# Turning and scattering of expert gates placed one panel sooner in a two-layer PEER decoder

## The edit

The four constants that place the turnings, the turning back and the scattering all become one smaller. Scattering thus has 14 panels for its 16 groups, where it had 13. VectorE's decoding takes up the low parts of panels 6 to 12, where it took 6 to 13; the eighth call finds none left and does nothing, and the low part of panel 13 comes behind the first group's one-hots.

```diff
+import itertools
...
-TURN = (11, 13)
-SCATTER = 13
-BACK = {12: (0, 1), 15: (2,)}
+TURN = (10, 12)
+SCATTER = 12
+BACK = {11: (0, 1), 14: (2,)}
...
                 def next_lo():
 
-                    split_lo(f"ahead{l}", next(lows))
+                    for j in itertools.islice(lows, 1):
+                        split_lo(f"ahead{l}", j)
...
-                for g in BACK[12]:
+                for g in BACK[SCATTER - 1]:
                     places(g)
```

## The program it belongs to

```python
def peer_mixer(h, w_q, subkeys, u_tab, v_tab):          # 8 heads, 128 x 128 keys, top 16
    q = (xc @ w_q).reshape(C, PEER_HEADS, 2, PEER_HALF)
    s = jnp.einsum("chpd,hpnd->chpn", q, subkeys)
    top_s, top_i = lax.top_k(s, PEER_TOPK)
    cand = top_s[:, :, 0, :, None] + top_s[:, :, 1, None, :]
    best_s, best_pos = lax.top_k(cand.reshape(...), PEER_TOPK)
    ia = take_along_axis(top_i[:, :, 0], best_pos // PEER_TOPK)
    ib = take_along_axis(top_i[:, :, 1], best_pos % PEER_TOPK)
    expert = ia * PEER_KEYS + ib
    g = jax.nn.softmax(best_s, axis=-1)
    act = gelu(einsum("chkd,cd->chk", u_tab[expert], xc)) * g
    return einsum("chk,chkd->cd", act, v_tab[expert])
```

## The kernel as it stood

| What | Measured |
|---|---|
| Time, median of 3 runs | 1874.1 us (1872.29 to 1877.06) |
| Profiled execution: its own time, its span | 1872.34 us, 1870.6 us |
| TensorE busy (matmuls) | 1854.6 us, 99% |
| VectorE, ScalarE, GpSimd busy | 1427.7, 998.2, 1039.0 us |
| Granted TensorE clock, mean | 0.994 |
| Panels between search and mixing, layer 0 | 204.20 to 298.69 us |
| One such panel with nothing between, start to start | 2.88 us |

### One profiled run, no edit

One profiled execution on the slowest core, in us unless ns is written; L12 is line 12 of the kernel. 1 busy time (PEld: TensorE's weight loads), 2 busy tenths in 40 slices (PEclk: granted clock), 3 DMA queues, 4 the chain that ended last, 5 costly groups with the idle time before them and its releaser, 6 DMA issues.

```text
span 1870.6 us, 37398 instructions
## 1 busy us (share of the span) xinstructions
PE 1854.6 (99%) x12427; PEld 1645.2 (88%) x12427; DVE 1427.7 (76%) x2818; ACT 998.2 (53%) x1578; POOL 1039.0 (56%) x508
## 2 busy tenths in 40 slices
PE   9999999999999999999999999999999999999998
PEld 8999999888888888887799999988888888888887
DVE  6757898899778977797764488977887688666866
ACT  4354555555555555554455645555555555555553
POOL 3877556766776776100063575677786777772000
PEclk8999999999999999999999999999999999999999
DMA  9987657889888988887633676567787778777764
GB/s 360 363 275 244 211 137 192 231 227 250 228 236 229 280 232 236 250 278 233 228 105 94 187 233 200 126 169 182 183 206 184 191 191 221 186 191 215 228 190 139
DMA packets 222024, 399.45 MB, mean 214 GB/s; under 512 B 84192, under 2 KB 131680, under 8 KB 221536
## 3 DMA queue, kind: packets, MB, share of 16 engines
q1 hardware_dynamic: 137856, 383.21, 63.7%
q0 software_dynamic: 55296, 0.22, 7.0%
q10 hardware_dynamic: 28768, 14.68, 2.8%
HBM read 382.11 MB, written 15.93 MB: 213 GB/s over the span
## 4 chain that ended last, share of the span: by engine, by line
PE 93%; DMA 2%; DVE 2%; ACT 1%; issue 1%; POOL 1%; DVEq 0%; SPq 0%; ACTq 0%; POOLq 0%
PE bank L686 36%; PE bank L671 18%; PE bank L676 9%; PE bank L650 6%; PE bank L655 6%; PE bank L651 6%; PE bank L717 1%; PE bank L705 1%; DMA raw<-in_panels 1%; PE bank L733 1%; DMA raw<-in_v_panels 1%; PE bank L530 1%; PE bank L510 1%; POOL w_lo L1391 1%; DVE w_lo L1452 1%
## 5 line engine op out<-in xcount | busy, mean ns | idle before, releaser
L1422 POOL DMA_INDIRECT gates_of_tile<-g_t,place x384 | 759.8, 1979 | 322.4 <-DMA gates_of_tile<-g_t,place 147.7
L1030 ACT CAST w_hi<-raw 128x1024 fp32r<-128x1024 f32 (+1 forms) x603 | 630.4, 1046 | 349.9 <-PE bank L686 100.5
L1452 DVE TENSOR_TENSOR w_lo<-raw,w_hi 128x1024 fp32r<-128x1024 f32 x488 | 597.2, 1224 | 233.1 <-PE bank L686 113.4
L671 PE MATMUL bank<-act_two,w_hi 128*128 128x512 f32 x1536 | 379.3, 389 | 0.0
L1391 POOL TENSOR_TENSOR w_lo<-raw,w_hi 128x1024 fp32r<-128x1024 f32 (+2 forms) x115 | 272.1, 2370 | 137.2 <-PE bank L531 56.0
L671 PEld LDWEIGHTS bank<-act_two,w_hi 128*128 128x128 f32 x1536 | 288.3, 188 | 59.8
L686 PE MATMUL bank<-w_hi,wt_hi 128*128 128x512 f32 x1024 | 324.4, 397 | 2.5 <-DVE wt_lo L1720 1.0
L686 PE MATMUL bank<-w_lo,wt_hi 128*128 128x512 f32 x1024 | 317.9, 391 | 0.0
L686 PE MATMUL bank<-w_hi,wt_lo 128*128 128x512 f32 x1024 | 317.0, 390 | 0.0
L650 PE MATMUL bank<-act_two,w_hi 128*128 128x256 f32 x984 | 246.3, 288 | 0.0
L651 PE MATMUL bank<-act_two,w_hi 128*128 128x256 f32 x984 | 241.2, 283 | 0.0
(11 more groups left out here) (264 smaller groups left out, 1884.7 us busy)
## 6 DMA issues: line engine op xcount, KB each, us to landing
raw<-in_u_panels SPq DMA_DIRECT2D x256, 512.0 KB, 3.8
raw<-in_v_panels SPq DMA_DIRECT2D x256, 512.0 KB, 3.6
raw<-in_panels SPq DMA_DIRECT2D x81, 512.0 KB, 4.9
ada<-in_ada_rows SPq DMA_DIRECT2D x56, 512.0 KB, 4.8
arena<-in_ada_rows SPq DMA_DIRECT2D x40, 512.0 KB, 7.0
gates_of_tile<-zero ACTq DMA_DIRECT2D x2, 4096.0 KB, 21.8
arena<-gates_of_tile SPq DMA_DIRECT2D x32, 256.0 KB
gates_of_tile<-g_t,place POOLq DMA_INDIRECT x384
```

Of the source, the lines that this page charges most:

```text
L671: pe.matmul(bank[:, 0:2 * T], w_hi[:, hi_slot, w], act_two[:, :, a], start=(k == 0), stop=False, skip_group_check=True)
L1030: nc.scalar.copy(w_hi[:, slot, 0:width], raw[:, slot, 0:width]).then_inc(hi_done, 1)
L1422: pool.indirect_dma_start(grid, bass.IndirectOffsetOnAxis(place[:, n:n + 1], 0), kept[:, n:n + 1], None, compute_op=ALU.add).then_inc(adde ...
L1452: dve.tensor_tensor(w_lo[:, lo_slot, 0:width], raw[:, slot, 0:width], w_hi[:, slot, 0:width].bitcast(F32), ALU.subtract).then_inc(lo_done, 1)
```

## On the chip

Run time stayed within half a per cent, up by 0.40%.

The changed kernel takes 1881.3 us at the median of 20 runs (1876.2 to 1890.9), the kernel before 1874.35 us in 20 runs beside it. The ratio is 1.0040 with a 95% interval of 1.0032 to 1.0048, so it is slower by about 7.5 us (the medians lie 7.0 us apart). The traced execution itself took 1879.3 us, its span is 1877.5 us.

What follows compares the result with a forecast made beforehand. The prediction took TensorE, busy 99% of the span, as the bound. Stands of 2.2 + 0.4 us in each of two layers made 5.2 us, plus a few tenths for restarts, giving 1879.4 us, range 1876.3 to 1882.3.

Steps and rivals of the forecast that it cites:

- The sum and its mechanism: Between search and mixing, TensorE stands 2.2 us at tile 0's turning, 0.4 us at tile 1's, per layer; 5.2 us.
- The chain through panel 10: VectorE's low part of panel 12 waits some 1.4 us for panel 10's slot; tile 1's decoding ends near 244.3 us.
- Nothing gives it back: Behind the stands TensorE is still the pacemaker, so the 5.2 us plus restarts are not recovered.
- Additions of gates at about the same time: Atomic additions of gates start about when they did before, since they hang on the same decoding; no size given.
- ScalarE holding back banks: ScalarE, in tile 0's copies, returns banks and place numbers late: 1 us more per layer, 1881.5 us; slower over 0.3%: chance 0.46.
- The size at the bound: Whole kernel at 1879.4 us, 0.28% over before, a hair inside 0.3%; chance within 0.3% 0.49.
- a few tenths for restarts: TensorE's restarts after its stands, added as a few tenths of a us to the 5.2 us sum.

## Afterwards

### Why the prediction was right in its mechanism and short in its size

**The sum and its mechanism: right.** The prediction said that the turnings are wanted one panel before VectorE has decoded the chosen experts: TensorE would stand 2.2 us (restart included) ahead of tile 0's turning and 0.4 us ahead of tile 1's, in each layer, 5.2 us in all and a few tenths for restarts. Measured: 2.02 and 0.43 us in layer 0, 1.96 and 0.44 us in layer 1, and with restarts 5.6 us over the two stretches of panels. This standing is the main cause: some 5.6 of the 7.5 us that the change costs. With VectorE relieved of three low parts (about 1 us each) and every place of the change kept, the stands vanish and the time is 1.0004 of the kernel before, the same as with that relief alone; without it the changed kernel is at 1.0040. With tile 0's turning alone one panel sooner the kernel is already at 1.0039 (the stand of 2.0 us in each layer, and 0.8 us for ScalarE that the full change doesn't have), and with turnings and first turnings back alone at 1.0043, so the sooner scattering has no share that can be seen.

**The chain through panel 10: right.** The prediction said that VectorE's low part of panel 12 has to wait until panel 10 is through, since it takes that panel's slot, and that this carries the delay to tile 1. The trace has VectorE standing 1.77 us there, against the 1.4 us estimated.

**Nothing gives it back: right.** The mixing takes 637.0 us after 636.9 in layer 0, and 632.4 us in layer 1 in both kernels. TensorE is the pacemaker there, and what it comes late it stays late.

**Additions of gates at about the same time: roughly right.** They begin at 248.09 us where they began at 245.34. Of the 2.75 us, 1.4 us are the late start of that execution. The rest comes from tile 1's decoding, on which the additions hang: it ends at 245.94 us after 242.86, so 1.7 us late within the panels, and behind it VectorE waits 0.97 us for ScalarE's kept gates, where it had a low part of 1.23 us to write before. No wait of TensorE for the additions shows in the mixing, which took as long as before.

**ScalarE holding back banks: named as a danger, and off here.** The prediction gave 1 us per layer to ScalarE sitting in tile 0's copies. It sits there, idle for 3.45 us ahead of the copy of the split gates. The Trainium skill, "TensorE: Matmul & The Clock Gate", in Part 1 (Architectural detail: the array is 16× 32×32, not 1× 128×128), calls ScalarE and VectorE strict first-in first-out, and the trace agrees: the cast of the next panel (at 244.82 us) and the gelu of panel 10 (at 245.77 us) come behind the copies, which start at 243.78 and 244.30 us. In the changed kernel TensorE never waits for that gelu: it ends at 246.14 us, and tile 1's turning stands ahead of panel 12, which needs the bank only at 248.12 us. With tile 0's turning alone sooner it does cost 0.8 us per layer.

**The size at the bound: short.** The forecast was 1879.4 us, 0.28% over and a hair inside 0.3%. Measured are 1881.3 us and 0.40%, with an interval above that bound. The term that was too small is what a stand costs beyond its length: "a few tenths for restarts". Stand and restart cost 5.6 us in the traced execution, and the ratio of the runs stands for 7.5 us, some 2 us more. By the granted clocks of the runs these 2 us are TensorE's lower clock. Taken over all runs of each kernel, span times mean granted clock, an estimate of the time at full clock, is 1866.0 us for the changed kernel and 1860.4 us for the one before, so 5.6 us more, as in the trace; the rest of the span, lost to the lower clock, is 14.3 us against 12.0 and 11.5 us in two sets of runs of the kernel before. With tile 0's stands filled by products of zeros the rest was 11.7 us and the kernel took 1879.1 us beside 1882.0 us for the changed one, with half the spread; its time at full clock stayed at 1865.7 us. Single stretches show it as well. In two of the eight traced 2 us stands (four traced executions of kernels with an unfilled stand, two layers each) the granted clock was at 0.50 for a good 3 us soon behind it, and those stretches took 1.4 us more than the same stretch in layer 0: 99.0 after 97.6 us with tile 0's turning alone sooner, 99.5 after 98.1 us with both turnings. By these two of eight the clock would come to only 0.7 us a run; both traced executions of the changed kernel held full clock behind their stands, and where the half clock stood in its slower runs no trace shows.

### What to carry to other kernels

Before a step is moved to an earlier place on the busiest engine, subtract: when does its input end, and when would the engine arrive. Here the slack was 0.8 us and the move took 2.88 us, so the 2.1 us of difference were lost at once and for good, in each layer. The engine that feeds the step looked idle enough by its share of the whole span (76%), and in the kernel before it was busy for 15.2 of the 16 us (228 to 244 us) in which it made the input of both turnings. And where slots rotate, the stand also holds up the feeding engine's next slot, so the second step is late as well.

### What the runs showed of the hardware

A stand of TensorE of only 2.0 us was now and then followed by half the clock. In layer 1 with tile 0's turning alone sooner, TensorE had stood from about 1172.6 to 1174.6 us and was busy from there on, and the granted clock fell from 1.00 to 0.50 at about 1176 us and was back at 1.00 from 1180 us. In six other stands of the same length it stayed at 1.00. With eight products of zeros in the place of the 2 us of standing the time lost to the lower clock fell from 14.3 and 14.7 us a run (two sets) to 11.7 us, where the kernel before has 12.0 and 11.5.

The same program takes different time from run to run, and the mean granted clock goes with it: the changed kernel's runs spread over 14.7 us in 20 (clock 0.988 to 0.995), those of before over 8.2 us in 20. The kernel before has no such stands, so its scatter has other places. In the traced executions it shows in the attention and search of layer 1, 201.8 us at a mean clock of 0.97 in the kernel before and 207.5 us at 0.95 in the changed kernel with the three narrow low parts. The Trainium skill, "TensorE: Matmul & The Clock Gate", Part 1 (What's actually happening), lists two states of the clock gate, 1.2 GHz when idle or cold and 2.4 GHz when busy, and says that how many matmuls at a kernel's start run in the lower one varies from run to run. The 0.50 of the windows is the lower state, and that only two of eight equal stands brought it is such a variation too, though behind a stand and not at the start.
